# Stick-breaking attention block: another order and split of VectorE's products, u from whole sets of 128 tokens, keys for two halves at once, four x slots

## The edit

- The local products of a step go from 4 to 5 instructions and those with the carry from 3 to 4; the order sets each behind one that it doesn't read. The last local product of step k+1 and its transposes stand behind the first carry product of step k. `val` has 4 parts for 3.
- For the steps of s = 7 and 6 with t = 0 the causal mask is a max on 16 partitions on VectorE, twice a step; the other steps with t = 0 keep the mask product on TensorE.
- u is computed for 128 tokens a block in one group of 8 matmuls; the 16 further tokens that the mixer needs of each of 16 blocks come from two more groups of 128 tokens (`uh`). Before, 144 tokens a block were done as two groups of 8 with 72 rows.
- k_mm goes over two halves (512 columns) with one weight load; x has four slots up to half 24, two of them in parts of BIG that are not yet used, then two.
- Of the squares of x, VectorE takes 4 instead of 20. w_in is loaded in 24 pieces, the columns of v first, ahead of x; a `pause` item holds back projections in the phases s = 2 and s = 1.

```diff
 def projections(s):
+    for c in (2 * (7 - s), 2 * (7 - s) + 1):
+        v = [[(("v_mm", h, par, part), 0.5) for part in range(4)] for h in (2 * c, 2 * c + 1) for par in range(2)]
+        k = [[(("k_mm", c, pr, part), 0.5) for part in range(4)] for pr in range(4)]
+        q = [(("q", c, part), 0.5) for part in range(4)]
...
+        if c >= 12 and c < 15:
+            out += [[(("pause", c), 10.0)]]
...
@@ make_plan
         score(4 * kk + 9)
-        if step(kk):
-            plan.items.append(("xt", kk))
         plan.flush()
         phases.gap(kk, 0)
         if step(kk):
-            plan.items.append(("xc", kk))
+            plan.items += [("xt", kk), ("xc", kk)]
         score(4 * kk + 10)
-        if step(kk):
-            plan.items.append(("val", kk, 0))
+        if step(kk + 1):
+            if STEPS[kk + 1][2] == 0 and STEPS[kk + 1][0] in MASKED_LATER:
+                plan.items += [("mask", kk + 1, 0), ("mask", kk + 1, 1)]
+            plan.items += [("loc", kk + 1, i) for i in range(4)]
         if step(kk + 2):
             plan.items.append(("sig", kk + 2, 1))
-        if step(kk + 1):
-            plan.items += [("loc", kk + 1, i) for i in range(4)] + [("tt", kk + 1)]
         plan.flush()
         phases.gap(kk, 1)
+        if step(kk):
+            plan.items += [("val", kk, 0)]
         score(4 * kk + 11)
+        if step(kk):
+            plan.items.append(("e", kk, 0))
+        if step(kk + 1):
+            plan.items.append(("loc", kk + 1, 4))
         if step(kk + 2):
             plan.items.append(("sig", kk + 2, 2))
+        plan.flush()
+        phases.gap(kk, 2)
+        if step(kk + 1):
+            plan.items.append(("tt", kk + 1))
         if step(kk):
-            plan.items += [("e", kk, 0), ("e", kk, 1)]
+            plan.items += [("e", kk, 1), ("val", kk, 1)]
             if is_last(kk):
                 plan.items.append(("end", kk))
-            plan.items.append(("val", kk, 1))
-        plan.flush()
-        phases.gap(kk, 2)
+            plan.items += [("e", kk, 2), ("e", kk, 3)]
         score(4 * kk + 12)
         if step(kk + 2):
             plan.items.append(("sig", kk + 2, 3))
-        if step(kk):
-            plan.items.append(("e", kk, 2))
         plan.flush()
         phases.gap(kk, 3)
...
 def on_vector(n):
-    return n % 2 == 1 and n < 40
+    return n % 2 == 1 and n < 8
...
                     for kc in (2 * part, 2 * part + 1):
-                        inst = e0.matmul(bank[0:72, :], lhsT=xu[i % 2][:, kc, par:144:2], rhs=WINU[:, kc, :],
+                        inst = e0.matmul(bank[:, :], lhsT=xu[i % 2][:, kc, :], rhs=WINU[:, kc, :],
...
+                elif kind == "mask":
+                    own = F[k % 3][64 * b:64 * b + 16, 1:9, :].rearrange("p j (h b t) -> p j h b t", h=2, b=2)[:, :, :, b, :]
+                    e0.tensor_tensor(out=own, in0=own,
+                                     in1=MK[64 * b:64 * b + 16].unsqueeze(2).to_broadcast([16, 8, 2, 128]),
+                                     op=ALU.max).then_inc(s_mask, 1)
...
                     elif part == 2:
-                        e0.tensor_tensor(out=f[:, 4:9:4, :], in0=f[:, 4:9:4, :], in1=f[:, 2:7:4, :],
+                        e0.tensor_tensor(out=f[:, 4, :], in0=f[:, 4, :], in1=f[:, 2, :],
+                                         op=ALU.mult).then_inc(s_loc, 1)
+                    elif part == 3:
+                        e0.tensor_tensor(out=f[:, 8, :], in0=f[:, 8, :], in1=f[:, 6, :],
                                          op=ALU.mult).then_inc(s_loc, 1)
...
+                    elif part == 2:
+                        e0.tensor_tensor(out=f[:, 1:6:2, :], in0=f[:, 1:6:2, :], in1=f[:, 0:5:2, :],
+                                         op=ALU.mult).then_inc(s_e, 1)
                     else:
-                        e0.tensor_tensor(out=f[:, 1:8:2, :], in0=f[:, 1:8:2, :], in1=f[:, 0:7:2, :],
-                                         op=ALU.mult).then_inc(s_e, 1)
+                        e0.tensor_tensor(out=f[:, 7, :], in0=f[:, 7, :], in1=f[:, 6, :], op=ALU.mult).then_inc(s_e, 1)
```

More of the change, by code:

```diff
@@ L56, in last_step, with masks_up_to @@
     return max(k for k in range(NS) if sequence(k) == q)
+MASKED_LATER = (7, 6)
+def masks_up_to(k):
+    return sum(2 for i in range(k + 1) if STEPS[i][2] == 0 and STEPS[i][0] in MASKED_LATER)
 def totals_before(k):
@@ L90, in phase_fills @@
         return projections(s - 1)
-    return [f for m in range(15, -1, -1) for f in pooled(m)]
+    return pooled()
 def outs(item):
     kind = item[0]
-    if kind in ("v_mm", "k_mm", "u", "q") and item[-1] < 3:
+    if kind in ("v_mm", "k_mm", "u", "uh", "q") and item[-1] < 3:
         return []
@@ L100, in outs @@
     if kind == "k_mm":
-        more = [("xt_load", item[1] + 2)] if item[1] % 2 == 1 and item[2] == 1 and item[1] < 30 else []
-        return [("k_mm_out",) + item[1:3]] + more
+        last = item[2] == 3 and item[1] > 0
+        return [("k_mm_out",) + item[1:3]] + ([("xt_free", item[1])] if last else [])
     if kind == "q":
-        return [("q_out", item[1])] + ([("xt_load", 2 * item[1] + 2)] if item[1] < 15 else [])
+        return [("q_out", item[1])] + ([("xt_free", 0)] if item[1] == 0 else [])
     if kind == "u":
-        more = [("xu_load", item[1] - 2)] if item[2] == 1 and item[1] >= 2 else []
-        return [("u_out",) + item[1:3]] + more
+        return [("u_out", item[1]), ("xu_load", XU_ORDER.index(item[:-1]) + 2)]
+    if kind == "uh":
+        return [("uh_out", item[1]), ("xu_load", XU_ORDER.index(item[:-1]) + 2)]
     if kind == "yp":
@@ L354 @@
         FILL[item] = len(FILL)
-    elif item[0] in ("v_mm", "u", "k_mm", "q") and item[-1] == 0:
+    elif item[0] in ("v_mm", "u", "uh", "k_mm", "q") and item[-1] == 0:
         FILL[item[:-1]] = len(FILL)
@@ L380, in build_program @@
     steps = din("steps", [128, 384])
-    masks = din("masks", [32, 1024])
+    masks = din("masks", [128, 1024])
+    maskmm = din("maskmm", [32, 1024])
     ident32 = din("ident32", [128, 128])
-    mixers = din("mixers", [2, 72, 1024])
+    mixers = din("mixers", [2, 128, 512])
+    mixhalo = din("mixhalo", [128, 1024])
     y_out = nc.dram_tensor("y_out", [2048, D], F32, kind="ExternalOutput").ap()
@@ L484, in w_in_stage @@
         def w_in_stage(k):
[L486 to L491, removed]
+            kc, lo = k % 8, (1024, 512, 0)[k // 8]
+            at = [r * 16384 + o for r in range(4) for o in (2048, 3072, 4096, 5120, 10240, 12288)][k]
+            return kc, lo, lo + 512, BIG[:, at:at + 1024].bitcast(F32)
         d_cst = sem("d_cst")
@@ L499, in build_program @@
         d_mm = sem("d_mm")
+        d_mh = sem("d_mh")
         d_gc = sem("d_gc")
-        d_win = [sem("d_win%d" % k) for k in range(16)]
+        d_win = [sem("d_win%d" % k) for k in range(24)]
         d_wu = sem("d_wu")
@@ L505, in build_program @@
         d_xu = [sem("d_xu0"), sem("d_xu1")]
-        d_xt = [sem("d_xt0"), sem("d_xt1")]
+        d_xt = [sem("d_xt%d" % k) for k in range(4)]
         d_xs = [sem("d_xs%d" % k) for k in range(4)]
@@ L596, in wait_stored, with wait_pair, xt_slot, xt_use @@
                 e.wait_ge(d_ys[1], 16 * (q - 28))
-        def wait_half(e, h):
-            if h % 2 == 0:
-                wait_fill(e, "q", h // 2)
-            else:
-                wait_fill(e, "k_mm", h, 1)
-                if h == 1:
-                    wait_fill(e, "q", 0)
+        def wait_pair(e, c):
+            if c == 0:
+                wait_fill(e, "q", 0)
+            else:
+                wait_fill(e, "k_mm", c, 3)
+        def xt_slot(h):
+            return h % 4 if h < 24 else h % 2
+        def xt_use(h):
+            return sum(1 for i in range(h + 1) if xt_slot(i) == xt_slot(h))
         def done(e, sem_, *item):
@@ L664, in load_gain @@
                              ).then_inc(d_gain[v % 2], 16)
-            load_xs(0)
-            load_xs(1)
             for k in range(8):
                 load_w_in(k)
-            load_xs(2)
-            load_xs(3)
-            for k in range(8, 16):
+            for n in range(4):
+                load_xs(n)
+            for k in range(8, 24):
                 load_w_in(k)
@@ L767, in pool_program @@
                 kind = item[0]
-                if kind == "xt_load":
-                    load_xt(item[1])
+                if kind == "xt_free":
+                    c = item[1]
+                    nxt = c + 2 if c < 11 else c + 1
+                    if c != 11 and nxt < 16:
+                        load_xt(2 * nxt)
+                        load_xt(2 * nxt + 1)
                 elif kind == "root":
@@ L907, in tensor_program @@
                 elif kind == "k_mm":
-                    _, h, g, part = item
-                    bank, out_sem, before, f = fill("k_mm", h, g)
+                    _, c, pr, part = item
+                    bank, out_sem, before, f = fill("k_mm", c, pr)
                     if part == 0:
+                        if c == 0:
```

(98 more changed lines are left out.)

261 lines of the change are left out of this document (155 added, 106 removed).

## The program it belongs to

```python
hn = rms_norm(h, g_mix_pre)
proj = hn @ w_in                      # 1024 -> [u 512 | q 512 | k 512 | v 512]
y_pool = pool_mixer(u, w_pool, scale) # trailing means over 2, 4, 8, 16 tokens, minus the token
# per head of 64, strictly causal:
z = (q @ k.T) * 64 ** -0.5
log_fail = where(mask, log_sigmoid(-z), 0)
after = cumsum(log_fail, reverse=True) - log_fail
o = where(mask, exp(log_sigmoid(z) + after), 0) @ v
h = h + rms_norm(concat[y_pool, rms_norm_head(o) * g_sb] @ w_out)
h = h + rms_norm(square(relu(rms_norm(h) @ w_up)) @ w_down)
h = h + sigmoid(h @ w_gate) * rms_norm(p @ w_ple)
```

## The kernel as it stood

| what | value |
|---|---|
| median of 3 runs | 2012.1 us (2002.81 to 2014.19) |
| profiled execution | 2009.33 us |
| its span, slowest core (core 2) | 2007.8 us |
| spans of the 8 cores | 1981.1 to 2007.8 us |
| granted TensorE clock, core 2 | 0.916 of full speed |
| TensorE (PE) busy | 1667.1 us, 83% |
| VectorE (DVE) busy | 1210.9 us, 60% |
| ScalarE (ACT) busy | 1005.5 us, 50% |
| GpSimd (POOL) busy | 283.3 us, 14% |
| squares of x on VectorE (L1368), 20 | 24.3 us, 1218 ns each |

### Profiler output for the unedited kernel

The page is one execution under the profiler, slowest core; times in us unless marked ns, Lnnn a source line. Parts: engine busy times, 40 slices in busy tenths (PEclk is TensorE's granted clock), DMA queues, the critical chain, the costliest instruction groups (busy, mean ns, idle before and its releaser), DMA issues.

```text
span 2007.8 us, 41156 instructions; the slowest of 8 cores (1981.1 to 2007.8 us)
## 1 busy us (share of the span) xinstructions
PE 1667.1 (83%) x15032; PEld 922.7 (46%) x15032; DVE 1210.9 (60%) x1673; ACT 1005.5 (50%) x1425; POOL 283.3 (14%) x520
## 2 busy tenths in 40 slices
PE   2798878878778878787888888846999999999996
PEld 1544434333334333333333333325666666666663
DVE  1356656677778887888888777732344343344343
ACT  2355545565666776666667777722233333233232
POOL 1111111121122121211111011110011000100100
PEclk9899877898889998988888998968999999999998
DMA  9652212224123322322226233334222231222211
GB/s 235 149 125 69 56 45 53 55 76 75 50 69 68 71 66 44 60 46 43 41 34 121 47 103 112 114 127 106 69 77 71 72 96 62 71 96 71 72 65 43
DMA packets 86524, 156.89 MB, mean 78 GB/s; under 512 B 20872, under 2 KB 55976, under 8 KB 84280
## 3 DMA queue, kind: packets, MB, share of 16 engines
q1 hardware_dynamic: 70056, 109.71, 16.8%
q0 software_dynamic: 16272, 44.54, 13.9%
HBM read 186.15 MB, written 29.39 MB: 107 GB/s over the span
## 4 chain that ended last, share of the span: by engine, by line
PE 58%; DVE 16%; issue 10%; ACT 9%; DMA 3%; POOL 1%; SPq 1%; DVEq 1%; ACTq 0%; POOLq 0%
PE BG L1129 9%; PE Z L1143 8%; PE PX L1096 7%; PE Z L1053 5%; PE BG L903 5%; PE BG L915 5%; PE Z L1046 3%; PE PX L1167 3%; ACT FT L1293 3%; PE BG L978 3%; PE PX L873 3%; DVE MS L1461 2%; DVE FT L1446 2%; DVE XT L1494 2%; DVE FT L1442 2%
## 5 line engine op out<-in xcount | busy, mean ns | idle before, releaser
L1293 ACT ACTIVATE FT<-Z 128x1024 f16<-128x1024 f32 x576 | 578.1, 1030 | 271.8 <-PE PX L1096 188.7
L1096 PE MATMUL PX<-FT,BIG 128*64 128x256 f16 x2304 | 231.7, 305 | 83.1 <-ACT FT L1300 39.1
L1053 PE MATMUL Z<-MS,BIG 64*128 64x256 bf16 x2304 | 243.0, 292 | 23.8 <-ACT FT L1293 23.6
L1129 PEld LDWEIGHTS BG<-MS,BIG 128*128 128x128 bf16 x4096 | 240.8, 98 | 31.7 <-issue 1.9
L1129 PE MATMUL BG<-MS,BIG 128*128 128x128 bf16 x4096 | 250.9, 220 | 1.7 <-DVE MS L1519 1.7
L1348 ACT ACTIVATE MS<-BG 128x512 f32<-128x512 f32 x128 | 76.4, 597 | 334.4 <-PE BG L1129 334.4
L1096 PEld LDWEIGHTS PX<-FT,BIG 128*64 128x64 f16 x2304 | 119.1, 116 | 204.2 <-issue 200.3
L903 PE MATMUL BG<-WIN,XT 128*128 128x512 bf16 x512 | 157.5, 420 | 43.8 <-DVE WIN L1360 31.2
L1476 DVE TENSOR_TENSOR FT<-FT 128x2048 f16<-128x2048 f16 x144 | 176.1, 1223 | 10.0
L1461 DVE TENSOR_TENSOR_SCAN MS<-PX,MS 128x520 f16<-128x520 f16 x144 | 177.5, 1232 | 0.0
L1531 DVE TENSOR_TENSOR FT<-MS 128x512 bf16<-128x512 f32 x64 | 44.3, 692 | 217.1 <-ACT MS L1348 217.1
(11 more groups left out here) (131 smaller groups left out, 2114.9 us busy)
## 6 DMA issues: line engine op xcount, KB each, us to landing
BIG<-xkp SPq DMA_DIRECT2D x64, 512.0 KB, 4.6
FT<-g_post SPq DMA_DIRECT2D x48, 512.0 KB, 3.8
XT<-xtp POOLq DMA_DIRECT2D x32, 512.0 KB, 6.2
wuscr<-w_up POOLq DMA_DIRECT2D x32, 256.0 KB, 4.8
wdscr<-w_down POOLq DMA_DIRECT2D x32, 256.0 KB, 4.2
BIG<-wuscr SPq DMA_DIRECT2D x2, 4096.0 KB, 15.4
BIG<-wdscr SPq DMA_DIRECT2D x2, 4096.0 KB, 15.1
WIN<-xh SPq DMA_DIRECT2D x11, 512.0 KB, 3.8
```

Source lines behind the costliest of these rows:

```text
L1053: inst = e0.matmul(z[:, hh * 512 + par * 256:hh * 512 + (par + 1) * 256], lhsT=KTP[pr][lo:hi, at:at + 128], rhs=QT2[s % 2][lo:hi, pr, :], ...
L1096: inst = e0.matmul(OB[lo:hi, :], lhsT=FVP[pr][:, at + lo:at + hi], rhs=F[k % 3][:, slot, hh * 256:(hh + 1) * 256], start=(t == 0 and part ...
L1129: inst = e0.matmul(BG[r % 2][:, i * 128:(i + 1) * 128], lhsT=WUP[:, kc, (4 * q + i) * 128:(4 * q + i + 1) * 128], rhs=hnT[b % 2][:, kc, :] ...
L1293: e0.activation(out=F[k % 3][:, 1 + 2 * a:3 + 2 * a, :].rearrange("p j (h t) -> p j h t", h=2), in_=Z[n % 2][:, :].rearrange("p (h j t) -> ...
```

## Forecast, written ahead of the run

VectorE was taken to bind the attention's middle, TensorE to be busier at 100 to 300 and 1200 to 1300 us. Savings of 30 (middle), 15 (last quarter), 15 (first) and 5 us (start) make 65: 1948 us, range 1908 to 1992.

## Measured

Run time went down by 2.8%.

The changed kernel takes 1955.5 and 1953.8 us; the ratio to the kernel before is 0.9717, with a 95% interval of 0.9655 to 0.978. That is 57 us less of 2012. Two of its four runs had one die at a lower clock (2037 and 2051 us); such runs are left out of all comparisons and medians here.

A forecast was written before the change was run, and what follows sets the result against it.

The forecast's parts named there:

- The size of one follower: VectorE in attention: a product reading the one just before it starts 0.79 us after, otherwise 0.59; 0.2 us each, four a step.
- What VectorE's time is worth: Attention: 92 us less of VectorE's time over 144 steps, of which not all reaches the end.
- the middle: Middle of the attention, where VectorE binds (busy 165 of 200 us from 700 to 900 us): about 30 us less.
- the first part with the masks: First part of the attention, where TensorE is busier at 100 to 300 us and loses mask products: 15 us less.
- the chain that the prediction named as its rival: Every step: scan, transposes, copy, product become one chain; waiting 0.8 us more than saved gives about 2055 us; slower, chance 0.07.
- a danger of denser work: Whole kernel: the granted clock may fall with denser work; no size given.
- The last quarter: End of the attention, TensorE busier at 1200 to 1300 us: 112 of 256 products for u fall away, 15 us less.
- net saving: Each attention step on VectorE: 0.8 us from removed followers minus 0.16 us for two added instructions, net 0.64 us.
- The start: Start of the kernel: it gets the columns of v first, some 5 us less.
- The masks: TensorE loses a quarter of its mask products, 21 of 84.9 us; masking the first eight steps costs VectorE about 20 us.
- the prediction's own list: Gains outside the middle: 15 us in the last quarter, 15 in the first with the masks, 5 at the start.

## Afterwards

### Why the prediction was right, and where it was wrong

**Main cause of the outcome.** VectorE's products no longer stand behind the instruction that writes their source. The step's new products and order alone, put into the kernel before, give a ratio of 0.9724 (0.9692 to 0.9756), the whole change 0.9717. All of the change without the step gives 0.9984 (0.9964 to 1.0005). And the changed kernel, with the same instructions and only four products per step put back behind their own sources, is at 0.9985 (0.9965 to 1.0006). So the measured gain hangs on VectorE's order; the split as such, the place of the transposes, u, keys, masks and slots bring none without it.

**The size of one follower: right.** (A follower is a product that stands right behind the instruction that writes its source.) The prediction read 0.2 us from a start 0.79 us behind one's own source against 0.59 us behind another. With followers put back, the trace shows 0.77 us, and with one other instruction between, 0.60; over all 576 followers of the 144 steps it is 0.17 us each, 99 us of VectorE's time (43 us more busy, since neighbours no longer overlap, and 56 us idle). The Trainium skill's page "VectorE: DVE Perf Modes", in "The DRAIN you can't avoid", says that a row of copies took the same time with and without semaphores between them. Here all products wait for a semaphore, and it matters whose: one that waits for the one just before it costs 0.2 us more than one that waits for an older one.

**What VectorE's time is worth: right in sum up to phase s = 2, by another path, and the clock's part is open.** The attention runs in phases, s = 7 to s = 0, of 4, 8, and so on to 32 steps. The prediction worked out 92 us less of VectorE's time and gave 30 us to the middle and 15 to the first part with the masks. Phases s = 4 to 2 lost 35 us, s = 7 to 5 lost 21. Not all that VectorE saved arrives: 59 us became new waits, 30 us of the scan for the transposes, and 81 us for the carry's copy where it was 52. These are the chain that the prediction named as its rival. Four followers, put back, took 99 us of VectorE's time and made the attention 49 us longer; the rest went into waits.

With the longer time the granted clock fell from 0.891 to 0.862. Between cores that run the same instructions the time of a phase moves by 0.84% for 1% of granted clock (correlation -0.96), and by that slope 30 of the 49 us go with the clock and 19 are left at equal clock. No run set the clock by itself, so how much of the loss it causes, and why delays of 0.2 us lower it, stays open. The prediction had the clock only as a danger of denser work. It went both ways: up in s = 6 to 2 (0.95 for 0.88 in s = 6, 0.95 for 0.90 in s = 4), down in s = 7, 1 and 0, and over the attention 0.891 for 0.902. The Trainium skill's page "TensorE: Matmul & The Clock Gate", under "A second HAM failure mode: psum-queue depth-cycling", tells of a kernel in which short idle times of TensorE between groups of matmuls kept its clock going up and down. The trace agrees in so far as the clock rose and fell here too, while TensorE was busy for 76 to 88% of each phase of the changed kernel; the runs don't show that its idle times are the reason.

**The last quarter: this step failed.** 15 us were to come from the last quarter, where 35 us of products for u fall away. The two last phases, s = 1 and s = 0, got 9 us longer (s = 0 alone 3 us). Three things stand against the gain.

- A wait that the change itself makes: 16 tiny transfers for the halo's scales take SyncE 7.65 us just ahead of the loads of u's weights, ScalarE waits 16.6 us for these with the sigmoids behind it, and the step takes 23.9 us instead of 7.8. With these transfers behind the loads the wait was 3.4 us and phase s = 1 took 11.8 us less.
- The chain. In s = 0 VectorE's waits for the transposes and for the carry's copy are 53.9 us instead of 26.9, 0.8 us more a step, where the prediction's net saving is 0.64 us a step. With the step alone put into the kernel before they are 75.0 us. The prediction had this as the way to be slower, for every step alike, and gave it no share of its sum; it came true in this phase.
- The clock in s = 0: 0.83 for 0.94. A lower clock also lengthens the transposes in the chain, so the two can't be told apart here.

The smaller work for u is real. With all but the step changed, s = 0 took 220.2 us, against 234.7 before; with the step alone it took 257.2, against 237.6 with both. So in s = 0 the new step costs 17 to 23 us, and the other parts, of which u is the one that acts there, give 15 to 20.

**The other terms.** The start: 5 us forecast, 5.7 measured. The masks: 21 us fewer of TensorE were forecast, the group shrank by 15.8 us since each product took longer, and VectorE spends 19.3 us on them; phase s = 7, where they count most, got 1.6 us longer. All parts but the step come to nothing by themselves; their clock was 0.864 for 0.902, and by the slope above, an estimate, they would save 34 us of attention at equal clock. The time of the rival doesn't come out of its own terms: 144 steps at 0.8 us are 115 us, the other parts give back 35 by the prediction's own list, and that makes 2092 us, not 2055.

**The total: right within its range.** 1948 us with 1908 to 1992 were forecast, 1954.7 was measured. By phases (mean of the cores) the last quarter, taken as s = 1 and s = 0, came out 24 us worse than forecast, and the parts ahead of it 12 us better. So the total is near in part because two errors of opposite sign met, which is luck.

### What to carry to other kernels

- Where two chains of products are open on VectorE, alternate them: an instruction behind its own source started 0.2 us later here, four of them in a step of 8 us made 2.7% of the kernel, and splitting one product in two for this costs less than 0.1 us. Look phase by phase whether VectorE or the chain sets the pace: in the last phase the new order cost 17 to 23 us.
- Compare the granted clock by phase before a difference is put down to an engine: a change that leaves TensorE's work alone moved it by 0.03 here, and by the slope between cores, an estimate, that goes with 30 us. And read each phase of the new kernel for one long step; a single wait of 17 us, from small transfers ahead of a needed load on one queue, hid in a total that looked as forecast.

### What the runs showed of the hardware that was not expected

- Of VectorE's own time the followers' cost adds up: two local ones took 56 us, the other two 43, all four 99. Of the attention's time they took 27, 12 and 49 us.
- The granted clock differs between phases of one kernel (0.83 to 0.96 before, mean of the cores), between cores in one phase (0.78 to 0.91 in s = 5 before), and between kernels that differ only in the order of VectorE's instructions (0.862 to 0.891 over the attention). More clock went with a lower time even where the kernel with the four followers was the one that got it (109.1 us at 0.94 against 114.6 at 0.86 in s = 5).
- Sixteen transfers of 16 x 1 numbers took SyncE's queue 417 to 745 ns each to issue, about as long as loads of 256 KB (8 in 4.1 us in one run, in 6.2 us in another).
